# Broadcasting the values of four sample rows in a recurrence: token-major rows and a selector, or feature-major columns, a unit matrix and one matmul with ones

### What is the reference?

```python
q = sigmoid(zq)
k = (1.0 - lb) * sigmoid(zf)        # 1 - f
f = lb + k
v = zi                              # h @ w_in, the columns of this head
S1 = f[:, None] * S0 + k[:, None] * v[None, :]    # 128 x 128, an output
o  = S1.T @ q
```

### What does the change do?

The values are projected feature-major like the gates (the weights stationary, the four rows moving), and copied to four fp32 columns. VectorE multiplies the 128 x 128 unit matrix, repeated four times, by these columns, broadcast; the result holds four diagonal matrices side by side. One fp32 matmul with a stationary matrix of ones sums over partitions, which puts v of each row on all partitions of the same PSUM tile as before. The 4 x 512 selector goes, with its two GpSimd operations.

```diff
-    sel = ar[0:4, 20560 + 1024:20560 + 2048].bitcast(F32)
...
-    P.op(POOL, lambda e: e.memset(sel, 1.0), writes=[dsel])
-    P.op(POOL, lambda e: e.affine_select(out=sel.rearrange("p (b n) -> p b n", b=4), in_=sel.rearrange("p (b n) -> p b n", b=4),
-                                         compare_op=ALU.is_equal, fill=0.0, base=0, pattern=[[-1, 4], [0, 128]],
-                                         channel_multiplier=1), writes=[dsel])
...
-        pi = ps.new()
-        for c in range(8):
-            mm(lambda: pi.t[0:4, 0:128], lambda c=c: ht[:, c, T:NT], lambda c=c: wv(2)(c), c == 0, c == 7, [wb.p(16)] + hdeps(c, T, NS), [pi.d])
-        it = s1.new()
-        iv = lambda: it.t.bitcast(F32)[0:4, 0:128]
-        P.op(DVE, lambda e: e.tensor_copy(out=iv(), in_=pi.t[0:4, 0:128]), reads=[pi.d], writes=[it.d])
+        pi = proj(wv(2), T, NS, wb.p(16))
+        P.op(DVE, lambda e: e.tensor_copy(out=fv(24, 28), in_=pi.t[:, 0:4]), reads=[pi.d], writes=[f.d])
+        dg = fw.new()
+        tt(lambda: dg.t[:, :].rearrange("p (b n) -> p b n", b=4), lambda: ident[:, :].unsqueeze(1).to_broadcast([128, 4, 128]),
+           lambda: fv(24, 28).unsqueeze(2).to_broadcast([128, 4, 128]), ALU.mult, [did, f.d], [dg.d])
         vb = ps.new()
-        for b in range(NS):
-            mm(lambda b=b: vb.t[:, b * 128:(b + 1) * 128], lambda b=b: sel[:, b * 128:(b + 1) * 128], iv, b == 0, b == 3, [dsel, it.d], [vb.d])
+        mm(lambda: vb.t[:, :], lambda: ones_f[:, :], lambda: dg.t[:, :], True, True, [dof, dg.d], [vb.d])
```

More of the change, by code:

```diff
@@ L697, in build_nc @@
     dxd = [[Dep() for _ in range(8)] for _ in range(6)]
-    dvec, dvc, dof, dob, did, dmo, dmb, dmh, drst, dsel = [Dep() for _ in range(10)]
+    dvec, dvc, dof, dob, did, dmo, dmb, dmh, drst = [Dep() for _ in range(9)]
     dS = [Dep() for _ in range(4)]
@@ L1142, in build_nc @@
     alld = [d for hf in dact1 for t in hf for d in t]
-    P.alias([d for i in range(3) for h in range(4) for d in dbr[i][h]] + [drst, dsel], alld)
+    P.alias([d for i in range(3) for h in range(4) for d in dbr[i][h]] + [drst], alld)
     dbrs = lambda i, h, t0: dbr[i][h][1 if t0 >= 1024 else 0]
@@ L1736, in build_nc @@
     dact2 = [[[Dep() for _ in range(NJ)] for _ in range(3)] for _ in range(2)]
-    olds = [dbr[i][h][k] for i in range(3) for h in range(4) for k in range(2)] + [drst, dsel] + [d for t in dmT[1] for d in t]
+    olds = [dbr[i][h][k] for i in range(3) for h in range(4) for k in range(2)] + [drst] + [d for t in dmT[1] for d in t]
     P.alias([d for t in dact2[0] for d in t], olds)
```

### What did one profiled run look like?

One profiled execution on the slowest core, in us unless ns is written; L12 is line 12 of the kernel. 1 busy time (PEld: TensorE's weight loads), 2 busy tenths in 40 slices (PEclk: granted clock), 3 DMA queues, 4 the chain that ended last, 5 costly groups with the idle time before them and its releaser, 6 DMA issues.

```text
span 1762.7 us, 38266 instructions; the slowest of 8 cores (1752.0 to 1762.7 us)
## 1 busy us (share of the span) xinstructions
PE 1736.4 (99%) x13987; PEld 1189.0 (67%) x13987; DVE 861.4 (49%) x1821; ACT 684.7 (39%) x1397; POOL 249.9 (14%) x475
## 2 busy tenths in 40 slices
PE   7999999999999999999999999999999999999998
PEld 4666666666676666676667666666666666666667
DVE  4667752222465646656656554674572223522225
ACT  6223331111266766676667622432241111311113
POOL 2111311111210100100100111111111111111100
PEclk9999999999999999999999999999999999999999
DMA  9955787557974661741742797678756656895632
GB/s 184 210 84 77 127 140 109 84 85 127 176 135 80 106 128 56 123 105 57 144 89 65 143 190 129 108 158 155 141 95 122 103 110 107 149 179 96 116 53 97
DMA packets 101461, 208.89 MB, mean 119 GB/s; under 512 B 12064, under 2 KB 40992, under 8 KB 100128
## 3 DMA queue, kind: packets, MB, share of 16 engines
q0 software_dynamic: 63936, 113.27, 46.1%
q1 hardware_dynamic: 37200, 93.14, 18.1%
q10 hardware_dynamic: 144, 0.03, 0.0%
HBM read 289.42 MB, written 74.22 MB: 206 GB/s over the span
## 4 chain that ended last, share of the span: by engine, by line
PE 96%; DVE 1%; issue 1%; ACT 1%; DMA 1%; DVEq 0%; ACTq 0%; POOLq 0%
PE ps L713 96%; DMA wr<-w_gu 0%; DVE fw L732 0%; DVE ht L736 0%; DVE xr L736 0%; DMA xr<-x_in 0%; PE ps L1438 0%; ACT fw L717 0%; DVE ar L732 0%; ACT xr L717 0%; DVE S L1472 0%; ACT fw L741 0%; DVE xr L726 0%; ACT xr L724 0%; ACT fw L719 0%
## 5 line engine op out<-in xcount | busy, mean ns | idle before, releaser
L713 PE MATMUL ps<-ht,wr 128*128 128x342 bf16 (+7 forms) x6912 | 1144.9, 313 | 2.7 <-DMA wr<-w_gu 1.0
L713 PEld LDWEIGHTS ps<-ht,wr 128*128 128x128 bf16 x6912 | 659.7, 98 | 340.0 <-issue 9.4
L713 PE MATMUL ps<-ar,wr 128*128 128x342 bf16 (+4 forms) x2784 | 407.2, 301 | 0.0
L717 ACT ACTIVATE fw<-ps 128x342 f32<-128x342 f32 (+3 forms) x406 | 193.2, 479 | 537.1 <-PE ps L713 536.6
L713 PEld LDWEIGHTS ps<-ar,wr 128*128 128x128 bf16 x2784 | 265.6, 98 | 119.9 <-issue 0.3
L732 DVE TENSOR_TENSOR ar<-ps,fw 128x342 bf16<-128x342 f32 (+3 forms) x222 | 122.9, 558 | 331.2 <-PE ps L713 321.7
L732 DVE TENSOR_TENSOR fw<-ps,fw 128x342 f32<-128x342 f32 (+2 forms) x276 | 140.3, 513 | 152.4 <-PE ps L713 138.7
L713 PE MATMUL ps<-wr,ht 128*128 128x128 bf16 (+1 forms) x2080 | 200.5, 221 | 0.6 <-DVE ar L732 0.5
L741 ACT ACTIVATE fw<-xr 128x342 f32<-128x342 f32 (+6 forms) x177 | 82.1, 475 | 268.7 <-DVE xr L736 226.6
L713 PEld LDWEIGHTS ps<-wr,ht 128*128 128x128 bf16 (+1 forms) x2080 | 155.4, 114 | 26.8 <-issue 4.0
L753 POOL DMA_DIRECT2D wr<-w_gu x176 | 93.1, 531 | 463.3 <-PE ps L713 425.5
(11 more groups left out here) (123 smaller groups left out, 918.5 us busy)
## 6 DMA issues: line engine op xcount, KB each, us to landing
wr<-w_gu POOLq DMA_DIRECT2D x176, 256.0 KB, 6.3
wr<-w_mg POOLq DMA_DIRECT2D x64, 256.0 KB, 6.4
wr<-w_dn POOLq DMA_DIRECT2D x60, 256.0 KB, 4.7
wr<-w_qkv POOLq DMA_DIRECT2D x36, 256.0 KB, 10.3
wr<-w_dn POOLq DMA_DIRECT2D x30, 192.0 KB, 4.4
xd_scratch<-xr SPq DMA_DIRECT2D x32, 171.0 KB, 7.2
xr<-xd_scratch SPq DMA_DIRECT2D x16, 342.0 KB, 9.3
y_out<-xr SPq DMA_DIRECT2D x16, 342.0 KB, 6.8
```

Of the source, the lines that this page charges most:

```text
L713: P.op(PE, lambda e: e.matmul(o(), lhsT=l(), rhs=r(), start=start, stop=stop, skip_group_check=True), reads=rd, writes=wr)
L717: P.op(ACT, lambda e: e.activation(out=o(), in_=i(), func=func, scale=scale), reads=rd, writes=wr, lead=lead)
```

### What were the times without the change?

| | before |
|---|---|
| median time of 3 runs | 1761.65 us (1760.58 to 1764.44) |
| the profiled execution, its time / span of its slowest core | 1764.44 / 1762.7 us |
| spans of the 8 cores | 1752.0 to 1762.7 us |
| busy, slowest core: TensorE (PE) / its weight loads (PEld) | 1736.4 us (99%) / 1189.0 us (67%) |
| VectorE (DVE) / ScalarE (ACT) / GpSimd (POOL) | 861.4 (49%) / 684.7 (39%) / 249.9 us (14%) |
| granted TensorE clock, mean of the cores | 0.996 to 1.000 of full speed |
| longest wait of TensorE, sum by releaser | 9.0 us in 3 waits, for a VectorE operation |

### What was expected?

TensorE, 96% of the chain that ended last, was taken to bound the kernel; four heads save 7 to 11 us, taken as 8.5 for the scheduler's new order, giving 1753 us, 8 times in 10 between 1747 and 1760.

### Did it help?

Run time stayed within half a per cent, down by 0.37%.

The changed kernel takes 1757.49 us (median of 12 runs) beside 1763.66 us for the kernel before: ratio 0.9963, 95% interval 0.9953 to 0.9973, about 6.5 us less.

The account below looks back on a forecast made before the run.

Parts of the forecast that it names:

- the 0.245 us of a lone narrow matmul: Token-major projection: one 4-wide matmul between 404-column ones costs about 0.245 us, far more than its 128 columns explain.
- the old matmuls: Per head, eight 4-wide projection matmuls cost about 2.0 us and four selector matmuls 2.0; together 3.3 to 4.0 us.
- the new ones: Per head after the change, eight 4-column matmuls and one fp32 matmul cost about 1.3 to 1.6 us together.
- the matmul with ones: One fp32 matmul per head, streaming the selectors' 512 columns: at most 1.26 us, estimated 1.0.
- the eight of 4 columns: Per head, the new projection's eight matmuls of 4 columns take 0.34 us together, as the gates' do.
- The saving: TensorE's narrow matmuls: 1.7 to 2.7 us saved a head, 7 to 11 us over four heads, 8.5 us taken.
- VectorE's new product: The extra diagonal product on VectorE, busy for 49% of the span, should be hidden.
- The term that was off: Time taken from TensorE's stream should come off the end; 8.5 us taken, since the new order gives some back.
- The strongest way to the other side: Reordered streams and a longer projection-to-state chain add TensorE waits, eating the saving and 4 us more: 1765.5 us.

### Why was the prediction right, and where a term was off?

The forecast was 1753 us, faster, since TensorE bounds this stretch and spends more on the narrow matmuls than on what replaces them. The kernel took 1757.5 us, within the range, and became faster by 6.5 us (ratio 0.9963), where 8.65 us had been forecast from a time before of 1761.65 us; over more runs that time is 1763.66 us.

**The main cause: changes of the stationary operand's shape.** In the kernel before, each run of 4-wide projection matmuls between 128-wide ones cost TensorE 0.19 us besides 0.06 us for each matmul, and each run of 4-row selector matmuls 0.28 us besides 0.23 us; 24 and 12 such runs per core came to 13.4 us, and the replacement costs 5.4 us. When the old kernel, in its old order and with all its columns, was merely given wide stationary operands, its TensorE stream (span less idle time, less what the lower clock cost) fell by 6.2 us, beside the 7.8 that the change saves, and the time by 0.19% (0.10 to 0.28%). When the narrow matmuls were left narrow but put in a row, eight of the projection cost 0.64 us together, and the stream fell by 5.6 us too. So it is the number of changes of shape that costs. The prediction read the 0.245 us of a lone narrow matmul rightly, but gave no reason for it. The Trainium skill, TensorEngine Tiling (Array Packing), section Key Properties, says that changing the tiling mode drains the TensorE. The traces agree in that a lone narrow matmul starts about 0.10 us late and the wide one behind it another 0.09 us, and that none is late with an operand of 100 or 128 columns; that a 4-wide operand is another tiling mode is not seen in a row.

**The sums of the prediction.** It put the old matmuls at 3.3 to 4.0 us a head; they cost 13.4 / 4 = 3.35 us. It put the new ones at 1.3 to 1.6; they cost 5.4 / 4 = 1.35, in part by luck: the matmul with ones cost 1.15 us in place of 1.0, and the eight of 4 columns 0.21 in place of 0.34, which was the time to the last one's end and not the step. The saving, forecast as 1.7 to 2.7 us a head, is 2.0, and 7.8 to 8.0 in all, close to the 8.5 us that the forecast took. Of this 6.2 us come with wide operands and about 1.1 from 4 columns in place of 128 (32 matmuls at 0.026 in place of 0.06 us); the matmuls with ones take 0.4 back, for they cost 4.6 us where wide selectors cost 4.2. Some 0.9 us are not attributed to one part, and no more than the scatter of the single cores' streams. VectorE's new product is nearly hidden: the only wait of TensorE that names it is one of 0.3 us.

**The term that was off.** The prediction expected time taken from TensorE's stream to come off the end, less a little for the scheduler's new order. In the mean of the executions the shortest core gained 8.0 us (1752.0 to 1744.0), the mean of the cores 8.2 and the slowest 7.3; the device time, whose kernel before was measured in another series, gained 6.5. In the profiled executions the stream gained 7.8 us and the mean core 5.9, for waits of TensorE and the lower clock after them took 2.0 us back. Of that 1.0 us is a new wait for a small VectorE operation in the step of the sample rows, which stands on every core after and on none before, so the change itself did give some back. Waits for instructions took another 1.4 us and the lower clock 0.6, while other waits shrank by 1.2. On one core of the changed kernel TensorE stands still for 4.05 us at 732 us, until 1.6 us after a late packet of its instruction queue has landed, and then runs at the lower clock level (mean 0.62 over the next 4 us), while another core has no such wait there. All 28 waits without a releaser of over 0.5 us in the two kernels' profiled executions end 1.0 to 1.7 us after such a packet. With the DRAM-to-DRAM copies of the window buffers cut away and nothing else changed, all waits of this kind were gone, the cores lay within 3 us, and the ratio to the kernel before fell from 0.9963 to 0.9903. So the slowest of eight cores is set by TensorE's stream and by waits for instructions that come with these copies, and the two don't simply add: when 32 useless narrow matmuls were put into the changed kernel the stream grew by 5.7 us, with wide ones by 0.7, and the device times were the same within their intervals (0.9975 and 0.9972), because the worst core of the former lost 22.9 us to idle time and lower clock and that of the latter 30.1, in one profiled execution of each. The same is seen with the wide operands in the old kernel, where 6.2 us of stream gave 3.4 us of time.

**The strongest way to the other side** was that the reordered streams and the longer chain from projection to state bring new waits that eat the saving and 4 us more. A new wait came, that of 0.8 to 1.9 us a core for the small VectorE operation, but it is far less than the 7.8 us saved.

**What stays open.** That the packets come late because the copies hold them up is argued: the waits went with the copies, and the DMA engines are full during some of them (share 1.08 from 732 to 736 us) or just before others (1.04 from 555 to 560 us, then 0.03, on the same core); the packets' own wait isn't seen. Nor is it shown why a slower stream meets less of it. So the split is shown for the stream, and only in part for the slowest core: the 6.5 us can't be divided among the parts of the change as exactly as the 7.8.

### What carries over to other kernels?

Cost a small matmul by the starts of its neighbours and not by its own duration: 4-wide and 4-row stationary operands look as short as others, but each change between them and wide ones cost 0.19 to 0.28 us here. Make such operands wide (even with columns that nobody needs), turn the product round so that the small side moves, or put the narrow ones in a row. And when the metric is the slowest of several cores, look at the spans of all: a gain in the bounding engine's stream may be whole on the undisturbed cores and half on the slowest, where other waits decide. Where a wait has no releaser, look at the packets of the instruction queue.

### What did the runs show of the hardware that was not expected?

- An fp32 matmul of 128 columns with a 128 x 128 stationary operand costs 0.22 us between bf16 ones, and no more for the change of type; with a 4 x 128 operand it costs 0.51.
- A stationary operand of 100 columns costs no more than one of 128: 0.06 us with 128 moving columns.
- DRAM-to-DRAM copies that no engine waits for took about 0.6% of the time (0.9963 to 0.9903), through waits of TensorE of up to 4 us for late packets of its instruction queue; after most of the longer ones the granted clock was at its lower level.
